# Routed experts: the token rows of a block are added up over the tiles by TensorE instead of VectorE

## The diff under test

Before, `one_hot` writes the token's row number (RC) at its slot, one tile after another, and a VectorE reduce adds the tiles; TensorE then sums over the partitions with two matmuls of one column each, one for each half of the 128 result rows. After, `one_hot` writes only ones and zeros and the reduce is gone. TensorE multiplies instead: `parts_of_slots` makes one matmul for each tile, with RC broadcast to 32 columns as the stationary operand, into 32 partitions of a PSUM bank of its own band; ScalarE copies the result to SBUF, twice side by side (`both_halves`); and `rows_of_slots` is one matmul that picks the first partition of each band and adds them, for all 128 result rows at once. In TensorE's order the first of these stands behind the gate and up products, the second behind the down product, in place of the sums at the end of the block. ScalarE's copy stands between its Silu and the copy of the transposed tokens. Two semaphores (`rp`, `re`) are new.

```diff
@@ -2227,7 +2227,7 @@
             HT = ar(M0 + 3072, 2, 2, CAP)
             YB = ar(M0 + 3328, 2, 512)
             OH = ar(M0 + 4352, NT, CAP)
-            ROWS = ar(M0 + 4608, 2, CAP)
+            ROWS = ar(M0 + 4608, 2, 2, CAP)
             DC = ar(M0 + 4864, NT)
             RC = ar(M0 + 4868, NT)
             LAST = ar(M0 + 4872, 1)
@@ -2288,11 +2288,16 @@
                     mm = e.transpose(PS[:, q, k * P:(k + 1) * P], XG[:, q, k::4], ident)
                 mm.then_inc(s("tr", q), 1)
 
+            used = slice(0, 32 * len(tiles))
+
+            def parts_of_slots(e, q):
+
+                for g, t in enumerate(tiles):
+                    mm = e.matmul(PS[32 * g:32 * g + 32, 7, 0:CAP], RC[:, t:t + 1].broadcast_to([P, 32]), OH[:, t, :], start=True, stop=True)
+                mm.then_inc(s("rp", q), 1)
+
             def rows_of_slots(e, q):
-
-                for c in range(2):
-                    mm = e.matmul(PS[half(c), 7, 0:1], ROWS[:, q], cst("ones")[:, 0:1], start=True, stop=True)
-                mm.then_inc(s("ixp", q), 1)
+                e.matmul(PS[:, 7, CAP:CAP + 1], ROWS[used, q], cst("first32")[used], start=True, stop=True).then_inc(s("ixp", q), 1)
 
             def down(e, i, b):
                 q, sl = b % 2, slot_of[b]
@@ -2314,6 +2319,8 @@
                     e.wait_ge(s("oh", b % 2), upto(0, b))
                     if b:
                         e.wait_ge(s("ixd", 1 - b % 2), upto(0, b - 1))
+                    parts_of_slots(e, b % 2)
+                    e.wait_ge(s("re", b % 2), upto(0, b))
                     rows_of_slots(e, b % 2)
                 e.wait_ge(s("xg", 0), 16)
                 transposes(e, 0)
@@ -2332,23 +2339,32 @@
                                     mm = e.matmul(PS[half(c), 2 + q, 0:FE], xt, W[:, sl, w:w + FE], start=k + hf == 0, stop=k + hf == 4)
                         mm.then_inc(s("gu", q), 1)
 
+                        e.wait_ge(s("oh", 1 - q), upto(i, b + 3))
+                        e.wait_ge(s("ixd", q), upto(i, b + 2))
+                        parts_of_slots(e, 1 - q)
                         e.wait_ge(s("xg", 1 - q), upto(i, b + 1) * 16)
                         transposes(e, 1 - q)
                         if b:
                             down(e, i, b - 1)
+                        e.wait_ge(s("re", 1 - q), upto(i, b + 3))
+                        rows_of_slots(e, 1 - q)
                         e.wait_ge(s("h", q), upto(i, b, 2))
                         e.sem_inc(s_tick, 1)
                         for k in range(2):
                             mm = e.transpose(PS[:, 4, k * CAP:(k + 1) * CAP], HB[:, q, k::2], ident[half(1), half(1)])
                         mm.then_inc(s("ht", q), 1)
-                        e.wait_ge(s("oh", 1 - q), upto(i, b + 3))
-                        e.wait_ge(s("ixd", q), upto(i, b + 2))
-                        rows_of_slots(e, 1 - q)
                     down(e, i, nb - 1)
 
             def act(e, ch):
                 def turned_rows(q):
                     e.activation(XT[:, q], PS[:, q, :].rearrange("p (k n) -> p k n", k=4), ACT.Copy).then_inc(s("xt", q), 1)
+                def both_halves(q):
+                    e.activation(ROWS[used, q], PS[used, 7, 0:CAP].rearrange("p (o n) -> p o n", o=1).broadcast_to([32 * len(tiles), 2, CAP]), ACT.Copy).then_inc(s("re", q), 1)
+                for b in range(3):
+                    e.wait_ge(s("rp", b % 2), upto(0, b))
+                    if b == 2:
+                        e.wait_ge(s("ixp", 0), 1)
+                    both_halves(b % 2)
                 e.wait_ge(s("tr", 0), 1)
                 turned_rows(0)
                 with e.Fori(0, pairs(e)) as i:
@@ -2358,6 +2374,9 @@
                         e.wait_ge(s("h", q), upto(i, b))
                         e.activation(SGL[:, q, :], PS[half(0), 2 + q, 0:FE], ACT.Silu).then_inc(s("sg", q), 1)
 
+                        e.wait_ge(s("rp", 1 - q), upto(i, b + 3))
+                        e.wait_ge(s("ixp", 1 - q), upto(i, b + 1))
+                        both_halves(1 - q)
                         e.wait_ge(s("tr", 1 - q), upto(i, b + 1))
                         e.wait_ge(s("gu", 1 - q), upto(i, b - 1, 2))
                         turned_rows(1 - q)
@@ -2374,24 +2393,23 @@
 
             def dve(e, ch):
 
-                def one_hot(q, blk, sl, turn, own):
+                def one_hot(q, blk, sl, turn, own, used=None):
 
                     x = e.value_load(EXPERT[0:1, bass.ds(turn * SLOTS + sl, 1)], min_val=0, max_val=NE - 1)
+                    if used is not None:
+                        e.wait_ge(s("rp", 1 - q), used)
                     e.tensor_tensor(DC[:, t0:NT].rearrange("p (t o) -> p t o", o=1), DEST[:, t0:NT, bass.ds(x, 1)],
                                     base[:, bass.ds(blk, 1)].rearrange("p (t o) -> p t o", o=1).broadcast_to([P, len(tiles), 1]), ALU.subtract).then_inc(s_own, 1)
                     e.tensor_copy(RC[:, t0:NT].rearrange("p (t o) -> p t o", o=1), RV[:, t0:NT, bass.ds(x, 1)]).then_inc(s_own, 1)
                     e.wait_ge(s_own, own + 2)
-
                     for t in tiles:
-                        mm = e.tensor_scalar(OH[:, t, :], cst("slotid"), DC[:, t:t + 1], RC[:, t:t + 1], ALU.is_equal, ALU.mult)
-                    mm.then_inc(s_own, 1)
-                    e.wait_ge(s_own, own + 3)
-                    e.tensor_reduce(ROWS[:, q], OH[:, t0:NT].rearrange("p t n -> p n t"), AX.X, ALU.add).then_inc(s("oh", q), 1)
+                        mm = e.tensor_scalar(OH[:, t, :], cst("slotid"), DC[:, t:t + 1], None, ALU.is_equal)
+                    mm.then_inc(s("oh", q), 1)
 
                 def indices(b, own):
                     q, col = b % 2, b % nb
 
-                    e.tensor_scalar(IXV[:, col:col + 1], PS[:, 7, 0:1], cst("halfid"), None, ALU.add).then_inc(s_own, 1)
+                    e.tensor_scalar(IXV[:, col:col + 1], PS[:, 7, CAP:CAP + 1], cst("halfid"), None, ALU.add).then_inc(s_own, 1)
                     e.wait_ge(s_own, own + 1)
                     e.tensor_scalar(IXG[:, col:col + 1], IXV[:, col:col + 1], 2 * FAR | (2 * T - 1), None, ALU.bitwise_and).then_inc(s("ixd", q), 1)
 
@@ -2409,19 +2427,19 @@
                     e.memset(IXS[:, q:q + 1], 2 * FAR).then_inc(s_own, 1)
                     e.memset(YB[:, q, :], 0.0).then_inc(s_own, 1)
                 for b in range(3):
-                    one_hot(b % 2, b, slot_of[b], 0, 4 + 4 * b)
+                    one_hot(b % 2, b, slot_of[b], 0, 4 + 3 * b, upto(0, b - 1) if b else None)
                     e.wait_ge(s("ixp", b % 2), upto(0, b))
-                    indices(b, 4 + 4 * b + 3)
+                    indices(b, 4 + 3 * b + 2)
                 with e.Fori(0, pairs(e)) as i:
                     for b in range(nb):
                         q = b % 2
-                        own = i * (5 * nb) + (16 + 5 * b - (b > 0))
-
-                        one_hot(1 - q, i * nb + b + 3, slot_of[(b + 3) % nb], i + (b + 3) // nb, own)
+                        own = i * (4 * nb) + (13 + 4 * b - (b > 0))
+
+                        one_hot(1 - q, i * nb + b + 3, slot_of[(b + 3) % nb], i + (b + 3) // nb, own, upto(i, b + 2))
                         e.wait_ge(s("sg", q), upto(i, b))
                         e.wait_ge(s("ht", q), upto(i, b))
                         e.tensor_tensor(HB[:, q, :], SGL[:, q, :], PS[half(1), 2 + q, 0:FE], ALU.mult).then_inc(s("h", q), 1)
-                        own = own + 3
+                        own = own + 2
                         if b:
                             results(i, b - 1, own)
                             own = own + 1
```

More of the change, by code:

```diff
@@ L271, in trunk @@
         phases = []
-        MOE = ("oh", "ixp", "ixd", "tr", "xt", "gu", "sg", "h", "ht", "hte", "y", "ye")
+        MOE = ("oh", "rp", "re", "ixp", "ixd", "tr", "xt", "gu", "sg", "h", "ht", "hte", "y", "ye")
         moe_dma = [{k: [own_sem(f"s_moe{l}_{k}{q}") for q in range(2)] for k in ("xg", "sc")} for l in range(depth)]
```

## What the kernel has to compute

```python
def _routed_experts(u, eidx, ew, w_gate, w_up, w_down):
    ...
    # the tokens are sorted by expert and cut into blocks of EXPERT_BLOCK rows
    def expert_block(args):
        xr, e = args
        hdn = jax.nn.silu(xr @ w_gate[e]) * (xr @ w_up[e])
        return hdn @ w_down[e]

    y = lax.map(expert_block, (xb, block_e)).reshape(rows, -1)
    return jnp.zeros_like(u).at[row_tok].add((y * row_w[:, None]).astype(u.dtype))

def _moe(u, w_router, router_bias, w_gate, w_up, w_down, w_sh_gate, w_sh_up, w_sh_down):
    eidx, ew = _route(u, w_router, router_bias)
    routed = lax.map(lambda a: _routed_experts(a[0], a[1], a[2], w_gate, w_up, w_down), (u, eidx, ew))
    shared = (jax.nn.silu(u @ w_sh_gate) * (u @ w_sh_up)) @ w_sh_down
    return shared + routed
```

## The kernel as it stood

| | before |
|---|---|
| median of 3 runs | 3105.51 us (3100.06 to 3106.78) |
| profiled execution, its own time | 3100.06 us |
| its span in the profile | 3097.6 us |
| TensorE busy (PE) | 2694.1 us, 87% |
| VectorE busy (DVE) | 1251.2 us, 40% |
| ScalarE busy (ACT) | 691.6 us, 22% |
| GpSimd busy (POOL) | 562.1 us, 18% |
| moved over HBM | 225 GB/s over the span |

### Its profile

How to read it: one execution, slowest core, us unless ns; L and a number is a source line. 1 busy time by engine, 2 the same in 40 slices (tenths; PEclk the granted TensorE clock), 3 DMA queues, 4 the chain that set the end, 5 groups by cost and what they waited for, 6 DMA issues and landing times. The chain is left out here.

```text
span 3097.6 us, 60060 instructions
## 1 busy us (share of the span) xinstructions
PE 2694.1 (87%) x23131; PEld 1617.4 (52%) x23131; DVE 1251.2 (40%) x3448; ACT 691.6 (22%) x1594; POOL 562.1 (18%) x556
## 2 busy tenths in 40 slices
PE   7988987699988899999999589898699598888885
PEld 4566456444446455555555245546586455444442
DVE  1045467400045455555555433467502433323334
ACT  1245444200001111111111214544200111111111
POOL 0010034100000232332233001024201022222220
PEclk9999988799998899999999889998799699999997
DMA  7188110112220999999997722010143589999995
GB/s 253 45 264 298 57 56 4 57 60 76 81 72 27 372 372 361 367 360 357 372 347 287 290 71 82 2 55 4 39 147 106 215 352 405 400 399 403 402 400 195
DMA packets 205963, 659.14 MB, mean 213 GB/s; under 512 B 28294, under 2 KB 40376, under 8 KB 188272
## 3 DMA queue, kind: packets, MB, share of 16 engines
q1 hardware_dynamic: 171132, 590.67, 49.8%
q0 software_dynamic: 28000, 50.64, 4.4%
q10 hardware_dynamic: 6676, 15.58, 1.4%
HBM read 648.07 MB, written 49.89 MB: 225 GB/s over the span
## 5 line engine op out<-in xcount | busy, mean ns | idle before, releaser
L2332 PE MATMUL PS<-BIG 128*64 128x256 f32 x5440 | 656.0, 396 | 70.7 <-issue 67.4
L2332 PEld LDWEIGHTS PS<-BIG 128*64 128x64 f32 x5440 | 408.9, 143 | 270.7 <-issue 102.4
L2252 POOL DMA_INDIRECT BIG<-u_d,IXG x176 | 180.5, 1026 | 880.6 <-DVE IXG L2396 862.3
L2304 PE MATMUL PS<-BIG 128*64 128x512 f32 x1360 | 329.3, 605 | 5.2 <-ACT BIG L2366 5.2
L1818 PE MATMUL PS<-UT,BIG 128*128 128x512 f32 (+1 forms) x768 | 254.8, 493 | 7.4 <-PEq L2676 4.2
L2359 ACT ACTIVATE BIG<-PS 64x256 f32<-64x256 f32 x170 | 64.0, 376 | 762.2 <-PE PS L2332 762.2
L1818 PEld LDWEIGHTS PS<-UT,BIG 128*128 128x128 f32 x768 | 147.3, 193 | 114.4 <-issue 104.0
L2257 POOL DMA_INDIRECT y_d<-BIG,IXS x174 | 177.5, 1020 | 80.9 <-issue 54.9
L2423 DVE TENSOR_TENSOR BIG<-BIG,PS 64x256 f32<-64x256 f32 x170 | 72.2, 425 | 259.4 <-ACT BIG L2359 259.3
L1898 DVE TENSOR_TENSOR BIG<-BIG,PS 128x512 f32<-128x512 f32 (+1 forms) x48 | 26.6, 554 | 365.9 <-PE PS L1831 365.9
L1119 PE MATMUL PS<-UT,BIG 128*128 128x512 f32 x384 | 173.0, 605 | 0.0
(11 more groups left out here) (391 smaller groups left out, 3459.7 us busy)
## 6 DMA issues: line engine op xcount, KB each, us to landing
BIG<-in_w_exp_gate SPq DMA_DIRECT2D x136, 1024.0 KB, 9.7
BIG<-in_w_exp_up SPq DMA_DIRECT2D x136, 1024.0 KB, 12.2
BIG<-in_w_exp_down SPq DMA_DIRECT2D x136, 1024.0 KB, 16.4
BIG<-in_w_ada SPq DMA_DIRECT2D x24, 2048.0 KB, 8.6
BIG<-in_w_in SPq DMA_DIRECT2D x22, 2048.0 KB, 8.4
BIG<-y_d SPq DMA_DIRECT2D x24, 1024.0 KB, 16.4
BIG<-in_w_out SPq DMA_DIRECT2D x4, 2048.0 KB, 8.0
BIG<-mod_d ACTq DMA_DIRECT2D x12, 512.0 KB, 6.0
```

What stands on the lines that cost most here:

```text
L2252: e.indirect_dma_start(out=XG[:, q, :], out_offset=None, in_=u_d.rearrange("t (h n) -> (t h) n", h=2), in_offset=bass.IndirectOffsetOnAxis ...
L2304: mm = e.matmul(PS[half(c), 5 + q, :], HT[:, q, k, :], W[:, sl, w:w + 512], start=k == 0, stop=k == 1)
L2332: mm = e.matmul(PS[half(c), 2 + q, 0:FE], xt, W[:, sl, w:w + FE], start=k + hf == 0, stop=k + hf == 4)
```

## A guess before measuring

The prediction took TensorE to bound the first layer and weights the second. About 0.42 us more for each of 102 first-layer blocks, 43 us, plus some 2 us of longer chain gave 3150 us, range 3126 to 3174 us.

## Measured

Run time went up by 1.2%.

| | before | after |
|---|---|---|
| median | 3103.81 us (3100.06 to 3106.78, 4 runs) | 3141.02 us (3134.5 to 3146.81, 4 runs) |
| ratio to before | | 1.0119 (1.0103 to 1.0136) |
| span of the profiled execution | 3097.6 us | 3146.4 us |
| TensorE busy | 2694.1 us | 2761.7 us |
| VectorE busy | 1251.2 us | 1136.7 us |

What follows compares the result with a forecast made beforehand.

Steps and rivals of the forecast that it cites:

- TensorE sets the pace of the first layer, the weights that of the second: Experts: first layer TensorE busy 98.85 of 100 us; second layer DMA share 1.01, TensorE about 15% to spare, changes hardly show.
- What leaves VectorE is worth nothing: Reduce in each block: removing its 0.61 us gains nothing, as VectorE is busy half the time and off the path.
- The new waits cost nothing: Loop block: comparisons end at 1212.91, before gate and up products at about 1213.7; ScalarE's copy has the whole down product.
- The band matmuls cost 0.25 to 0.4 us: TensorE, each block: eight added records of 64 columns with narrow stationary operands, estimated at 0.25 to 0.4 us.
- The wide sum costs 0.25 us in place of 0.13 us: TensorE, each block: two records with 128-column stationary operand, taken as 0.25 us, replace four one-column records holding 0.13 us.
- 102 blocks pay the same: First layer's experts: each of 102 blocks takes about 0.42 us more, 43 us together.
- The new order could win back the cost: Rival, block end: narrow matmuls overlap, new order removes as much idle time; about 3100 us; chances 0.05 faster, 0.05 same.
- The longer chain ahead of each loop, some 2 us: The three blocks ahead of each loop get a longer chain, some 2 us in all.

## Review

### Why the prediction was right, and where a step was off

The main cause of the slowdown is the matmul work that the change puts on TensorE in the experts of the first layer, where TensorE has no time left. It was busy 98.85 of 100 us there before and 99.26 of 100 us after. An inner block (any but the first and the last of the six in a turn) went from 6.65 to 7.09 us, the stretch of the first layer's experts, from the first to the last start of the gate and up products, from 687.1 to 725.0 us, and the whole kernel from 3103.81 to 3141.02 us. The new work is of two kinds: the band matmuls (one for each tile of tokens, in bands of 32 columns) and the wide sum (one matmul for all 128 result rows, in place of two for 64 rows each). Three stretches split the 37.9 us:

| kernel | first layer's stretch | step |
|---|---|---|
| before | 687.1 us | |
| old sums in the new place, nothing else changed | 682.0 us | -5.1 us: the order |
| and with the band matmuls and ScalarE's copy, sums still of 64 columns | 705.4 us | +23.4 us: the band matmuls |
| and with one sum of 128 columns, the whole change | 725.0 us | +19.6 us: the wide sum |

Each stretch is one profile and holds delays of 1 to 2 us that don't repeat: its first block takes from 6.70 to 8.22 us in these four. The turn of six blocks that repeats, from one first block's gate and up products to the next turn's, is free of them: 40.52, 40.25, 41.66 and 42.91 us, that is steps of -0.27, +1.41 and +1.25 us, which over 17 turns is -4.6, +24.0 and +21.3 us.

Point by point:

- **TensorE sets the pace of the first layer, the weights that of the second.** Held. With the band matmuls issued twice the first layer grew by another 11.6 us. The second layer took 565.8 us before and 566.7 us after, at 402 GB/s in both.
- **What leaves VectorE is worth nothing.** Held for the reduce. VectorE's busy share in the first layer fell from 52% to 38%, and a reduce of the same shape put back as dead work, which brought it to 44%, left the time at 3140.38 us and the turn at 42.91 us.
- **The new waits cost nothing.** Held within an inner block: TensorE shows no idle time there ahead of the band matmuls or the last sum. At the end of a turn it shows more than before, ahead of the last down product; that comes of the order and is told below.
- **The band matmuls cost 0.25 to 0.4 us.** Held at the lower end, 0.25 us. But the forecast priced eight records of work, and the work is less than half of it: a second set right behind the first cost 0.11 us. Going over to bands of another width, 0.10 us by the starts of the groups, makes up most of the rest.
- **The wide sum costs 0.25 us in place of 0.13 us.** Too low. It held TensorE for 0.31 us, and undoing the width alone gave back 0.25 us of a block, since sums of 64 columns also start 0.10 us sooner behind the down product. The forecast counted 0.12 us for this term.
- **102 blocks pay the same.** This step failed. The sum was 0.42 us times 102, 43 us. The four inner blocks of a turn paid a little more, 0.44 us, the first paid almost nothing, and the last paid 0.59 us. The first block has no down product to cover ScalarE and VectorE, so TensorE waited there before the hidden-value transposes, and the new work filled that wait. The waits of TensorE over the first layer, first before, then after (columns: who waited for whom, us in total, times, longest):

```profile
PE PS L2342 <- DVE BIG L2423: 7.2, 17, 0.4
PE PS L2304 <- ACT BIG L2366: 2.5, 16, 0.2
```

```profile
PE PS L2309 <- ACT BIG L2385: 5.5, 15, 0.4
```

The 17 waits for VectorE, one for each turn, are gone after. The first block of a turn takes 5.22 us from gate and up products to the next before, and 5.24 us after. The lines run from the start of a turn's last block to that of the next turn's second block; before:

```profile
1216.72 3.65 PE L2332 MATMUL PS<-BIG 128*64 128x256 f32 x32
...
1222.86 0.45 PE L2342 MATMUL PS<-CB,BIG 64*128 64x64 f32 x2
1223.23 0.28 PE L2294 MATMUL PS<-CB,BIG 128*64 128x1 f32 x4
1223.67 1.94 PE L2304 MATMUL PS<-BIG 128*64 128x512 f32 x8 [0.15 <-ACT BIG L2366]
1225.43 3.62 PE L2332 MATMUL PS<-BIG 128*64 128x256 f32 x32
...
1230.16 0.42 PE L2342 MATMUL PS<-CB,BIG 64*128 64x64 f32 x2 [0.42 <-DVE BIG L2423]
...
1230.65 3.65 PE L2332 MATMUL PS<-BIG 128*64 128x256 f32 x32
```

After:

```profile
1229.84 3.67 PE L2339 MATMUL PS<-BIG 128*64 128x256 f32 x32
...
1236.56 0.45 PE L2354 MATMUL PS<-CB,BIG 64*128 64x64 f32 x2
1237.37 1.94 PE L2309 MATMUL PS<-BIG 128*64 128x512 f32 x8 [0.37 <-ACT BIG L2385]
1239.14 3.62 PE L2339 MATMUL PS<-BIG 128*64 128x256 f32 x32
...
1244.38 3.67 PE L2339 MATMUL PS<-BIG 128*64 128x256 f32 x32
```

The last block of a turn goes from 8.71 to 9.30 us. Its last down product waits for ScalarE's copy of the transposed hidden values, and from the transposes to that product it is 0.81 us before and after. The old sums stood in this gap and cost nothing there, so taking them away gives nothing back, and the last block pays for both new groups in full. The wait of 0.37 us there shows with the old sums in the new place too (5.9 us in all, against 2.5 us before). So a turn pays 0.02 + 4 * 0.44 + 0.59 us, 2.37 us, and the 17 turns some 40 us. That the forecast's 43 us came so near is in part luck: the wide sum was sized too low, and the first blocks, which pay nothing, make up for it. The stretch itself shows 37.9 us, as the kernel before had some 2 us of single delays that the changed kernel didn't have (7.49 against 6.70 us in its first block, and 8.12 instead of 6.65 us in one inner block).

- **The new order could win back the cost.** This was the strongest rival, with about 3100 us: narrow matmuls that hide abreast in their bands, and a new order that removes idle time. The bands do run abreast, but the set still held TensorE for 0.25 us. The order does win something, 5.1 us, which the run with the order alone shows as a ratio of 0.9973 (0.996 to 0.9987). It was an eighth of what the matmuls cost.
- **The longer chain ahead of each loop, some 2 us.** Not seen in the time. From the first block's matmuls to the second's it is 3.42 us before and 3.77 us after in the first layer. But from the first of these matmuls to the loop's first gate and up products it is 12.33 us before and 12.13 us after, and 10.64 and 10.91 us in the second layer, since TensorE then waited less for the gathered tokens (1.21 instead of 3.12 us, and 1.05 instead of 2.92 us).

The forecast came to 45 us in all, and 37.2 us were measured. The blocks and the chain explain some 5 of these 8 us. The rest isn't resolved: the stretch between the two layers' experts alone varies by 10 us from one profile to another.

### What to carry to other kernels

Find the engine that has no time left in the stage, and read a price on it from the start of one group to the start of the next, since the durations of neighbours overlap (0.38 us of duration held the engine for 0.31 us). Work taken off an engine with slack returned nothing here, 0.61 us of VectorE's reduce in each block, and work put on the full engine was paid in full in most blocks. Before multiplying by the number of blocks, look for those with a wait in them, and ask both what new work the wait will hide and what old work it hides already. Here every sixth block had 0.42 us idle on the full engine and hid the new work; and in the block before it the old sums ran inside a wait, so that removing them saved nothing.

### What the runs showed of the hardware

- Small matmuls in four bands of 32 columns run abreast: with the band matmuls issued twice, eight more records of 64 columns took 0.11 us, 14 ns for each. A record of the gate and up products, 256 columns in two bands of 64, takes 3.50 / 32 = 0.11 us at the same granted clock of 1.00, or 27 ns for every 64 columns.
- Behind a long group, changing the width of the stationary operand had a price of its own. Behind the gate and up products (bands of 64 columns) the band matmuls started after 3.60 us with 32 columns and, when they were widened to 64 columns, after 3.50 us. Behind the down product (bands of 64 columns) the last sum started after 1.87 us with 128 columns and after 1.77 us with two of 64 columns. That is 0.10 us for each of these two changes, about as much as the band matmuls' own work. Behind the four short records of the old sums it was at most 0.03 us: they held TensorE for 0.16 us ahead of transposes with 128 columns and for 0.13 us ahead of gate and up products with 64. The Trainium skill, page "TensorEngine Tiling (Array Packing)", section "Tiling Modes", says that changing the tiling mode drains TensorE, while separate tiles of one mode work in parallel. Both pairs of starts and the 14 ns above agree with it; no run shows the draining itself.
